# Four small vectors read as rows and turned into columns on TensorE, with the load of x moved to the end of ScalarE's queue

## The diff under test

c is read as 8 rows of 128 numbers into `c_rows`, and the three other vectors as 32 rows into `vec_rows`. TensorE turns each of the two with one matmul against the identity, into `bank[1]` and `bank[2]`. ScalarE and VectorE read silu's input from `bank[1]`; VectorE copies the other columns out of `bank[2]` ahead of the modulation. The load of `x_in`, which stood second in ScalarE's queue, stands last.

```diff
-        mod1_b = at("mod1_b", [P, 2 * NK], F32, R1 + 15 * KB + 64)
-        gain1 = at("gain1", [P, NK], F32, R1 + 15 * KB + 128)
+        mod1_gain = at("mod1_gain", [P, 3 * NK], F32, R1 + 15 * KB + 64)
+        mod1_b, gain1 = mod1_gain[:, 0:2 * NK], mod1_gain[:, 2 * NK:3 * NK]
+        c_rows = at("c_rows", [NK, P], F32, R1 + 4 * KB)
+        vec_rows = at("vec_rows", [4 * NK, P], F32, R1 + 5 * KB)
...
-            sc.dma_start(c_col[:, 0, :], c.rearrange("a (k p) -> p (a k)", p=P), allow_slow_non_contiguous=True).then_inc(c_in, 16)
+            sc.dma_start(c_rows[:], c.rearrange("a (k p) -> (a k) p", p=P)).then_inc(c_in, 16)
             xv = x[0].rearrange("(n p) d -> p n d", p=P)
-            sc.dma_start(x_in[:], xv).then_inc(x_got, 16)
-            sc.dma_start(mod1_b[:], ada_b[:, 0:2 * D].rearrange("a (k p) -> p (a k)", p=P), allow_slow_non_contiguous=True).then_inc(mod1_got, 16)
-            sc.dma_start(gain1[:], norm1_gain.rearrange("a (k p) -> p (a k)", p=P), allow_slow_non_contiguous=True).then_inc(mod1_got, 16)
+            sc.dma_start(vec_rows[0:2 * NK, :], ada_b[:, 0:2 * D].rearrange("a (k p) -> (a k) p", p=P)).then_inc(mod1_got, 16)
+            sc.dma_start(vec_rows[2 * NK:3 * NK, :], norm1_gain.rearrange("a (k p) -> (a k) p", p=P)).then_inc(mod1_got, 16)
+            sc.dma_start(vec_rows[3 * NK:4 * NK, :], mix_out_gain.rearrange("a (k p) -> (a k) p", p=P)).then_inc(mod1_got, 16)
             sc.dma_start(neg_sink[0:64, :], attn_sinks[:, 0:4].broadcast_to([64, 4])).then_inc(small_got, 16)
             sc.dma_start(neg_sink[64:128, :], attn_sinks[:, 4:8].broadcast_to([64, 4])).then_inc(small_got, 16)
             sc.dma_start(fbias[:], forget_bias.broadcast_to([P, FOX])).then_inc(small_got, 16)
-            sc.dma_start(head_gain[:], mix_out_gain.rearrange("a (k p) -> p (a k)", p=P), allow_slow_non_contiguous=True).then_inc(head_gain_got, 16)
-            sc.wait_ge(c_in, 16)
-            a.activation(c_col[:, 1, :], c_col[:, 0, :], ACT.Sigmoid).then_inc(c_sig, 1)
+            sc.dma_start(x_in[:], xv).then_inc(x_got, 16)
+            sc.wait_ge(c_turned, 1)
+            a.activation(c_col[:, 1, :], bank[1][:, 0:NK], ACT.Sigmoid).then_inc(c_sig, 1)
...
-            link(v.tensor_tensor(c_col[:, 2, :], c_col[:, 0, :], c_col[:, 1, :], ALU.mult))
+            link(v.tensor_tensor(c_col[:, 2, :], bank[1][:, 0:NK], c_col[:, 1, :], ALU.mult))
...
-            ve.wait_ge(mod1_got, 32)
+            ve.wait_ge(vec_turned, 1)
+            link(v.tensor_copy(mod1_gain[:], bank[2][:, 0:3 * NK]))
+            link(v.tensor_copy(head_gain[:], bank[2][:, 3 * NK:4 * NK]))
             ve.wait_ge(ada_summed, 4)
...
-            ve.wait_ge(head_gain_got, 16)
...
+            pe.wait_ge(consts, 7)
+            pe.wait_ge(c_in, 16)
+            t.matmul(bank[1][:, 0:NK], c_rows[:], ident[0:NK, 0:NK], start=True, stop=True).then_inc(c_turned, 1)
             pe.wait_ge(consts, N_CONST)
-            for i in range(2):
-                ada_columns(i)
+            ada_columns(0)
+            pe.wait_ge(mod1_got, 48)
+            t.matmul(bank[2][:, 0:4 * NK], vec_rows[:], ident[0:4 * NK, 0:4 * NK], start=True, stop=True).then_inc(vec_turned, 1)
+            ada_columns(1)
```

More of the change, by code:

```diff
@@ L230, in build_program @@
         dve_chain, act_chain = sem("dve_chain"), sem("act_chain")
+        c_turned, vec_turned = sem("c_turned"), sem("vec_turned")
         c_sig, rstd_ready = sem("c_sig"), sem("rstd_ready")
@@ L238, in build_program @@
             "score_done", "score_read", "max_ready", "exp_ready", "swa_ready", "tri_ready", "sb_read", "stick_ready"))
-        lf_ready, head_gain_got = sem("lf_ready"), sem("head_gain_got")
+        lf_ready = sem("lf_ready")
         acc_ready, sum_done, row_ready, row_stored = (sem(n) for n in ("acc_ready", "sum_done", "row_ready", "row_stored"))
@@ L846, in _ @@
                 ada_first(i)
-            ve.wait_ge(mod1_got, 32)
+            ve.wait_ge(vec_turned, 1)
+            link(v.tensor_copy(mod1_gain[:], bank[2][:, 0:3 * NK]))
+            link(v.tensor_copy(head_gain[:], bank[2][:, 3 * NK:4 * NK]))
             ve.wait_ge(ada_summed, 4)
-            link(v.tensor_tensor(mod1[:], bank[0][:, 0:2 * NK], mod1_b[:], ALU.add))
-            link(v.scalar_tensor_tensor(mod1[:, NK:2 * NK], mod1[:, NK:2 * NK], 1.0, gain1[:], ALU.add, ALU.mult))
+            link(v.tensor_tensor(mod1[:], bank[0][:, 0:2 * NK], mod1_b, ALU.add))
+            link(v.scalar_tensor_tensor(mod1[:, NK:2 * NK], mod1[:, NK:2 * NK], 1.0, gain1, ALU.add, ALU.mult))
             ve.wait_ge(ht_read, 2 * NT)
```

## The program it belongs to

```python
def reference(x, c, norm1_gain, ..., ada_w, ada_b, w_in, ..., mix_out_gain, w_out, ...):
    c_act = jax.nn.silu(c)                                   # c: (1, 1024)
    mod = c_act @ ada_w[l] + ada_b[l]                        # ada_w: (1024, 6144)
    shift1, scale1, gate1, shift2, scale2, gate2 = jnp.split(mod, 6, axis=-1)
    h = modulate(rmsnorm(x, norm1_gain[l]), shift1, scale1)  # h * (1 + scale) + shift
    x = x + gate1[:, None, :] * hybrid_mixer(h, w_in[l], attn_sinks[l], forget_bias[l],
                                             mix_out_gain[l], w_out[l])
    h = modulate(rmsnorm(x, norm2_gain[l]), shift2, scale2)
    x = x + gate2[:, None, :] * moe_ffn(h, ...)
    ...
```

## The kernel as it stood

| what | us |
| --- | --- |
| median of three runs (lowest, highest) | 1737.09 (1735.92, 1746.32) |
| the profiled execution: its own time | 1732.82 |
| the profiled execution: its span | 1731.0 |
| PE busy; VectorE busy; ScalarE busy | 1486.0; 514.1; 214.1 |
| ScalarE's sigmoid of c starts | 29.78 |
| VectorE's first step on `ada_w` starts; one chunk takes | 30.23; 6.0 |
| ALiBi tables on VectorE | 42.05 to 44.4 |
| sums of squares of x on ScalarE | 31.42 to 36.1 |
| first projection on TensorE starts | 59.97 |
| SyncE's issue of `w_in`'s first chunk begins | 16.70 |

### Its profile

The page is one execution under the profiler, slowest core; times in us unless marked ns, Lnnn a source line. Parts: engine busy times, 40 slices in busy tenths (PEclk is TensorE's granted clock), DMA queues, the critical chain, the costliest instruction groups (busy, mean ns, idle before and its releaser), DMA issues.

```text
span 1731.0 us, 19690 instructions
## 1 busy us (share of the span) xinstructions
PE 1486.0 (86%) x6866; PEld 588.0 (34%) x6867; DVE 514.1 (30%) x1217; ACT 214.1 (12%) x517; POOL 168.1 (10%) x160
## 2 busy tenths in 40 slices
PE   0899999977989779998779877789988989997894
PEld 0475545544323223332223222223322333332231
DVE  2555747475212112222112211112211222221122
ACT  1212324321000000000000000000000000000002
POOL 1000000040111001110101010011101101110100
PEclk9999998985999999999999999999999999999997
DMA  9515621424889998889998999987698985399813
GB/s 300 186 50 174 240 67 80 140 88 168 335 317 396 399 404 315 295 295 405 399 404 314 402 399 405 404 317 266 235 399 317 404 316 194 107 399 404 329 21 115
DMA packets 155815, 484.86 MB, mean 280 GB/s; under 512 B 25008, under 2 KB 28080, under 8 KB 155536
## 3 DMA queue, kind: packets, MB, share of 16 engines
q1 hardware_dynamic: 134144, 443.59, 66.5%
q0 software_dynamic: 11440, 25.73, 6.2%
q10 hardware_dynamic: 10208, 15.25, 2.7%
HBM read 465.38 MB, written 19.15 MB: 280 GB/s over the span
## 4 chain that ended last, share of the span: by engine, by line
PE 40%; SPq 34%; DMA 8%; DVE 3%; issue 3%; ACT 1%; ACTq 0%; POOLq 0%; DVEq 0%
SPq L425 33%; PE bank L1435 18%; PE bank L1446 9%; DMA wring<-in_expert_w_down_dram 7%; PE bank L1348 3%; PE bank L1238 2%; PE bank L1267 1%; PE bank L1453 1%; PE bank L1324 1%; PE bank L1499 1%; PE bank L1461 1%; PE bank L1387 1%; PE bank L1426 1%; PE bank L1291 1%; DVE ada_acc L868 1%
## 5 line engine op out<-in xcount | busy, mean ns | idle before, releaser
L1435 PE MATMUL bank<-wring,xT 128*64 128x512 f32 x3072 | 708.5, 599 | 103.8 <-DMA wring<-in_expert_w_gate_up_dram 103.3
L1435 PEld LDWEIGHTS bank<-wring,xT 128*64 128x64 f32 x3072 | 209.5, 137 | 532.8 <-issue 322.5
L1446 PE MATMUL bank<-wring,aT 128*64 128x512 f32 x1536 | 358.2, 599 | 32.8 <-DMA wring<-in_expert_w_down_dram 32.8
L1139 DVE TENSOR_SCALAR lin<-bank 128x256 f32<-128x256 f32 x96 | 40.7, 424 | 667.5 <-ACT sig L746 667.5
L528 POOL DMA_INDIRECT acc_rows<-y_row,row_now x48 | 75.9, 1580 | 1132.5 <-DVE y_row L1154 1112.0
L1446 PEld LDWEIGHTS bank<-wring,aT 128*64 128x64 f32 x1536 | 102.4, 136 | 243.2 <-issue 187.8
L746 ACT ACTIVATE sig<-bank 128x256 f32<-128x256 f32 x96 | 36.9, 384 | 747.2 <-PE bank L1435 747.2
L1238 PE MATMUL bank<-hT,ring 128*128 128x512 f32 x208 | 94.5, 611 | 1.2 <-DVE hT L853 1.2
L751 ACT COPY aT<-bank 128x256 f32<-128x256 f32 x96 | 35.7, 372 | 426.8 <-PE bank L1453 426.8
L1348 PE MATMUL bank<-ring,oT 128*128 128x512 f32 x128 | 59.0, 616 | 0.2 <-DVE oT L945 0.2
L1041 DVE TENSOR_SCALAR row_fill<-bank,scatter_base 128x1 f32<-128x1 f32 x50 | 13.8, 277 | 149.0 <-PE bank L1421 149.0
(11 more groups left out here) (247 smaller groups left out, 988.0 us busy)
## 6 DMA issues: line engine op xcount, KB each, us to landing
wring<-in_expert_w_gate_up_dram SPq DMA_DIRECT2D x256, 1024.0 KB, 18.4
wring<-in_expert_w_down_dram SPq DMA_DIRECT2D x128, 1024.0 KB, 18.4
ring<-in_ada_w_dram SPq DMA_DIRECT2D x12, 2048.0 KB, 12.9
ring<-in_w_in_dram SPq DMA_DIRECT2D x2, 2048.0 KB, 8.3
ring<-in_w_out_dram SPq DMA_DIRECT2D x2, 2048.0 KB, 15.3
ring<-in_w_in_dram SPq DMA_DIRECT2D x3, 1024.0 KB, 8.7
x_in<-in_x_dram ACTq DMA_DIRECT2D x1, 2048.0 KB, 17.3
ring<-in_w_in_dram SPq DMA_DIRECT2D x8, 256.0 KB, 5.9
```

Source lines behind the costliest of these rows:

```text
L1435: mm = t.matmul(bank[b][PT * c:PT * c + PT, :], xT[:, k % 4, k // 4, :], wring[:, place_of(UPC * b + q), kk, c * CW:(c + 1) * CW], start=F ...
L1446: mm = t.matmul(bank[2][PT * hf:PT * hf + PT, :], aT[:, b, m, c, :], wring[:, place_of(2 * UPC + q), kk, hf * CW:(hf + 1) * CW], start=(k ...
```

## Expected

Until the first projection VectorE's chain was taken to bound the kernel, started late by ScalarE's queue. Projections starting near 41.5 instead of 59.97 us, 18.4 us earlier, took 1737.09 us to 1719, range 1711 to 1729.

## On the chip

Run time went down by 0.78%.

| | before | after |
| --- | --- | --- |
| median of 16 runs (lowest, highest), us | 1744.41 (1735.25, 1748.56) | 1730.18 (1715.94, 1734.64) |
| ratio, 95% interval | | 0.9922 [0.9898, 0.9945] |
| span of the profiled execution, its mean granted clock | 1731.0, 0.968 | 1729.1, 0.961 |
| first projection starts, us | 59.97 | 45.61 |

The kernel is 0.8% faster. The first three runs of before had a median of 1737.09; over 16 runs it is 1744.41.

A forecast was written before the change was run, and what follows sets the result against it.

The forecast's parts named there:

- the limit and the mechanism: Until the first projection: VectorE's chain bounds, ScalarE's queue sets its late start; an earlier start moves all later stages forward unchanged.
- c's elements stood in x's way: x's load on ScalarE's queue: some 4 of its 17.3 us were spent behind c's elements; landing expected near 20 to 21.
- the first two chunks: VectorE before the variance: c's weights ready near 8 us, two chunks (2 x 6.0 us) and ALiBi tables (2.4) end about 23.
- that wait: VectorE's wait before the variance: x's load ends it last, squares end near 25.5 us, variance near 26 instead of 44.42.
- the time and the range: Whole kernel: 1719 us, range 1711 to 1729.
- The oversized gain: First projection: starts near 41.5 us instead of 59.97, 18.4 us earlier.
- The outcome most believed in: Whole kernel: faster by over 1%, chance 0.55; within 1% had 0.43, slower 0.02.
- what the change adds: Added transposes and copies before the first projection: under 1 us, lying in waits.
- The strongest way to the other side: Shared DMA engines: x and first projection weights land 15 us later than reckoned, VectorE waits for them; time about 1735 us.

## Review

### Why the prediction was right and wrong

**Main cause of the measured outcome.** The kernel became 0.8% faster (1744.41 to 1730.18 us; ratio 0.9922, interval 0.9898 to 0.9945) because ScalarE is no longer held by issuing element-by-element loads of small vectors. Before, its sigmoid of c stood behind issues of which one took 16.17 us and the next 5.92 us; after, no issue takes over 0.61 us, the sigmoid comes at 6.27 us instead of 29.78, and TensorE's first projection at 45.61 instead of 59.97. The sigmoid's 23.5 us became only 14.4 us, because VectorE then has to wait for the second chunk of `ada_w` weights, which landed at 21.8 us. "At equal clock" below means that the effect of TensorE's granted clock, 1.38 us for each 0.001 as fitted over all kernels, is taken out; so measured, the change is worth 14.8 us. With c alone read as rows, c lay ready at 3.2 us and the sigmoid still came at 25.40; the gain was 3.1 us at equal clock. With the three other vectors read element by element again, but from GpSimd's queue, 11.7 of the 14.8 us stayed.

**Right: the limit and the mechanism.** The prediction said that ScalarE's held queue sets the late start, and that an earlier start moves all later stages forward. The changed kernel and six variants between it and the kernel before, with first projections from 43.1 to 56.2 us, bear it out: the time at equal clock fell by as much as the first projection came earlier, within 2 us each.

**Right: c's elements stood in x's way.** Of the 17.3 us of x's load some 4 were put down to c's column load ahead of it. With c alone as rows it took 12.8 us, 4.5 less. After the change x landed at 19.5 us, where 20 to 21 was reckoned. The terms given, an issue near 5.5 us and a load of 17.3 less 4 us, add up to 18.8 and not to 20 to 21; measured were an issue at 4.49 and a load of 15.0 us.

**Wrong: the first two chunks.** The step that failed is that VectorE's first two chunks and the ALiBi tables end at about 23 us. It let VectorE start at 8 us and run through, as if the weights were there. The first `ada_w` chunk landed at 11.5 us and the second at 21.8, VectorE waited 4.83 and 4.30 us for them, and the tables ended at 30.0. So the variance came at 30.05 us and not near 26, and the first projection at 45.61 and not 41.5: 14.4 us of gain and not 18.4. It also follows that x's load does not end that wait last, as was predicted. Moving x shows it: in second place it landed 5.3 us earlier, and the first projection moved by 0.7 us. But x's bytes hold the second chunk up: in the kernel before with only x moved last in the queue, and so issued at 20.39 us, the second chunk landed at 15.3 us instead of 20.3.

VectorE's rows of the kernel before could not show when the chunks landed, because it came late and waited for none. Their own loads show it, each alone in a window of the DMA issues (0.8 to 1.2 us and 1.4 to 1.8 us; last column: us to landing), with their issues in the timeline:

```profile
0.79 0.45 SPq L411 DMA_DIRECT2D ring<-in_ada_w_dram  x1
...
1.28 0.58 SPq L411 DMA_DIRECT2D ring<-in_ada_w_dram  x1
```

```profile
ring<-in_ada_w_dram SPq DMA_DIRECT2D x1, 2048.0 KB, 8.6
...
ring<-in_ada_w_dram SPq DMA_DIRECT2D x1, 2048.0 KB, 19.0
```

So before the change the two chunks were there at 9.4 and 20.3 us. From 20.3, with 6.0 us for the second chunk, 2.4 for the tables and 15.5 for what follows, the first projection comes at about 44.2 us (an estimate from these rows), 1.4 us from the 45.61 measured. The bytes agree: x and two chunks are 6.3 MB, which at the 334 GB/s of the first 30 us take 18.8 us; from about 2 us, when data begins to flow, that ends near 21.

**Wrong: the time and the range.** 1719 us was 18.1 us off a median of three runs, 1737.09. Over 16 runs that median is 1744.41. The mean granted clock varied from 0.956 to 0.969 over the other runs of the same kernel, and the time with it, so a median of three is partly luck. The measured 1730.18 us lies 1.2 us above the range of 1711 to 1729. The oversized gain puts the centre 4 us too low, and the low base of three runs another 7 us. Either alone would have left the time inside the range (about 1723 and 1726 us); together they did not. The measured ratio on the old base would give 1723.5 us; so the range did not allow for its base. The outcome most believed in, faster by over 1%, did not come: the gain is 0.8%.

**Right: what the change adds.** The prediction put the added transposes and copies, under 1 us, into waits. TensorE's two turns (0.59 and 0.63 us) and VectorE's two copies (0.18 and 0.17 us) fell into waits: from the variance to the first projection it took 15.56 us after and 15.55 before.

**The strongest way to the other side** was that x and the first projection weights, which share the DMA engines, land 15 us later than reckoned. They did not: x came at 19.5 us, and TensorE's first projection waited only for VectorE's modulation, as before. The sharing itself was real, but it fell on the second `ada_w` chunk, where nothing was put down for it.

**Still open.** With x held back until the first chunk had landed, that chunk still came only past 10 us, 1.3 us sooner than after the change. What holds 2 MB for so long was not settled; full DMA engines do not, since from 8 to 10 us they moved 170 GB/s there and were busy to 0.60 (141 GB/s and 0.48 after the change). With c read element by element the first chunk came at 9.2 to 9.4 us, and with c as rows at 10.1 us or later; no run shows why. No run issued x only behind the second chunk with a free queue, so what the second wait could still give back is not known.

### What to carry to other kernels

A load whose elements are strided can cost the engine that issues it more than its bytes, here 16.17 and 5.92 us of held issues: look in the timeline for long issues ahead of an engine's first real work, and give such loads a contiguous form, or a queue whose engine has nothing urgent. When a late engine is to start earlier, ask when its data would have been there. Its own rows do not show that while it waits for nothing, but the time to landing of each load in the same trace does, and the bytes ahead of the data and the rate check it. Before a difference of 1% is read from two profiles, put their granted clocks side by side: here 0.007 of clock hid over 12 of 14.4 us.

### What the runs showed of the hardware

- A short issue can be held too: behind the column loads the issue of a 1 KB broadcast took 5.92 us, and 0.54 us after the change. The length of the first held issue varied with what stood ahead: 16.17 us behind c, x and the bias, 13.83 behind x and the bias, 10.56 behind c and the bias. One column load of 1024 elements alone held nothing (issues of 0.51, 0.70 and 0.58 us).
- The same kernel with the same data had mean granted clocks from 0.956 to 0.969 in its runs (before), and over all kernels the time followed by about 1.4 us for each 0.001. The largest differences between the profiled executions lie from 250 to 350 us: the clock was 0.91 before, 0.85 after and 0.80 with x held back, with TensorE 95 to 97% busy in all three.
- A 2 MB load is slowed by another 2 MB load beside it: the second `ada_w` chunk landed at 15.3 us with x issued at 20.39 us, and at 20.3 us with x issued at 1.33 us, in two kernels that differ only in the place of x.
